# Gate groups of the last head group run between its query groups, block of columns by block of columns

## The edit

The last head group's gate groups are ordered by column block. The first four (all four heads of columns 128 to 639) run ahead of the query groups; the other eight run one behind each of the first eight query groups, with a further attention item behind each. The weights of a group are now taken from its kind and head group and not from a running count. GpSimd's product waits for the gates of its own columns. The event "end" 8 now stands behind the twelfth gate group, which follows the eighth query group.

```diff
-    for j in range(4):
+
+    def gate(j, g, c0, n):
+        ev.append(("gate", num["c"], num["m"], j, g, c0, n))
+        num["c"] += 1
+        num["m"] += 1
+
+    for j in range(3):
         for g in range(4):
             for c0, n in GATE_BLOCKS:
-                ev.append(("gate", num["c"], num["m"], j, g, c0, n))
-                num["c"] += 1
-                num["m"] += 1
+                gate(j, g, c0, n)
                 attend(1, False)
         ev.append(("end", 2 + 2 * j))
         for i in range(1, 10):
             tok("q", j, i)
-            attend(1 if j < 3 else 2, True)
+            attend(1, True)
         ev.append(("end", 3 + 2 * j))
-    flush(len(pending)) if len(pending) < 3 else flush(2)
+
+    gates = [(g, c0, n) for c0, n in GATE_BLOCKS for g in range(4)]
+    for g in gates[0:4]:
+        gate(3, *g)
+        attend(1, False)
+    for i in range(1, 10):
+        tok("q", 3, i)
+        attend(1, True)
+        if i < 9:
+            gate(3, *gates[3 + i])
+            if i == 8:
+                ev.append(("end", 8))
+            attend(1, False)
+        if len(pending) == 2:
+            flush(2)
+        attend(1, False)
+    ev.append(("end", 9))
     while pending:
         flush(2)
     attend(len(items), True)
...
+        loaded = []
+
         def group(c, blk, lhsT, rhs, cols=512):
-            if c in (0, AFTER[0], AFTER[1], AFTER[2], AFTER[3], AFTER[4], AFTER[5], AFTER[6], AFTER[7], AFTER[8]):
+            if blk not in loaded:
+                loaded.append(blk)
                 pe.wait_ge(wa_ld[blk % 3], 16 * (blk // 3 + 1))
...
+                blk = {"k": 0, "v": 1, "q": 3 + 2 * j}[kind]
...
+                blk = 2 + 2 * j
...
-                pool.wait_ge(gt_dve, 12 * (jj + 1))
+                pool.wait_ge(gt_dve, 12 * (jj + 1) if jj < 3 else 36 + 4 * min(qc0 // 512 + 1, 3))
```

More of the change, by code:

```diff
@@ L636, in values @@
             ins.then_inc(PV_pe, 1)
-        blk = 0
         for ev in EV:
@@ L674, in tensor_engine @@
                 values(ev[1])
-            else:
-                blk += 1
         pe.wait_ge(att_pool, NI)
```

## What the kernel has to compute

```python
h = x @ w_in
q, k, v, g = jnp.split(h, [ATTN_WIDTH, ATTN_WIDTH + KV_WIDTH, ATTN_WIDTH + 2 * KV_WIDTH], axis=-1)
q = partial_rope(q.reshape(B, T, N_HEADS, HEAD_DIM), pos)   # and k
...
s = jnp.einsum('bcqkgd,bclkd->bckgql', qb, kb) * scale      # keys of chunks c-2, c-1, c
p = sink_probs(s, sink)
o = jnp.einsum('bckgql,bclkd->bcqkgd', p, vb).reshape(B, S, ATTN_WIDTH)
y = (o * jax.nn.silu(g)) @ w_out
x = layer_norm(ALPHA * x + y)
```

## The kernel as it stood

| what | value |
|---|---|
| median of three runs | 1275.16 us |
| the profiled execution's own time | 1274.75 us |
| its span (slowest core) | 1273.7 us |
| PE busy | 1139.8 us, 89% |
| DVE busy | 601.4 us, 47% |
| ACT busy | 444.3 us, 35% |
| POOL busy | 348.1 us, 27% |
| share of TensorE in the chain that ended last | 76% |
| DMA, mean over the span | 104 GB/s |

### Its profile

One profiled execution on the slowest core, in us unless ns is written; L12 is line 12 of the kernel. 1 busy time (PEld: TensorE's weight loads), 2 busy tenths in 40 slices (PEclk: granted clock), 3 DMA queues, 4 the chain that ended last, 5 costly groups with the idle time before them and its releaser, 6 DMA issues.

```text
span 1273.7 us, 20873 instructions; the slowest of 8 cores (1265.5 to 1273.7 us)
## 1 busy us (share of the span) xinstructions
PE 1139.8 (89%) x7152; PEld 625.8 (49%) x7152; DVE 601.4 (47%) x1118; ACT 444.3 (35%) x919; POOL 348.1 (27%) x333
## 2 busy tenths in 40 slices
PE   1979989989899877699999999999999999459996
PEld 1534444444444433344456666666666666324442
DVE  0320137647557655387761222322223226369996
ACT  1211135345345455223232122222222222256674
POOL 1210012112122222200000344433344338024564
PEclk9999989989999988699999999999999999769998
DMA  8695792344225130884338699775677756961234
GB/s 124 113 153 79 109 126 29 47 65 58 39 39 67 20 49 1 169 223 162 133 83 135 94 135 138 117 123 90 96 104 114 117 90 113 148 195 76 109 108 165
DMA packets 104147, 132.41 MB, mean 104 GB/s; under 512 B 6414, under 2 KB 93070, under 8 KB 98990
## 3 DMA queue, kind: packets, MB, share of 16 engines
q0 software_dynamic: 66288, 69.54, 41.1%
q1 hardware_dynamic: 37756, 61.54, 16.4%
HBM read 172.03 MB, written 29.70 MB: 158 GB/s over the span
## 4 chain that ended last, share of the span: by engine, by line
PE 76%; DVE 8%; issue 6%; DMA 6%; ACT 3%; POOL 0%; DVEq 0%; SPq 0%; ACTq 0%; POOLq 0%
PE psA L597 25%; PE pC L700 10%; PE pg L717 9%; PE pa L717 9%; PE pb L717 9%; PE pc L729 5%; DMA cs<-cst 2%; PE pE L785 2%; DMA xb<-xcat 2%; DVE zt L1177 2%; PE pS L614 2%; DVE x32e L970 1%; PE pOD L632 1%; DMA ck<-ck 1%; PE psT L646 1%
## 5 line engine op out<-in xcount | busy, mean ns | idle before, releaser
L597 PE MATMUL psA<-W,B 128*128 128x512 bf16 x896 | 217.9, 402 | 4.6 <-DVE SG L1056 2.4
L597 PEld LDWEIGHTS psA<-W,B 128*128 128x128 bf16 x896 | 89.0, 103 | 119.7 <-issue 33.9
L1276 POOL TENSOR_TENSOR E<-cmask,wpolys 128x1152 bf16<-128x1152 bf16 x64 | 133.7, 2120 | 0.4
L597 PE MATMUL psA<-B,W 128*128 128x512 bf16 (+1 forms) x768 | 131.0, 326 | 2.4 <-DVE SG L1056 2.4
L717 PE MATMUL pa<-x1T,cw 128*128 128x368 bf16 (+1 forms) x768 | 125.8, 316 | 0.3 <-issue 0.3
L717 PE MATMUL pb<-x1T,cw 128*128 128x368 bf16 (+1 forms) x768 | 125.8, 316 | 0.0
L717 PE MATMUL pg<-x1T,cw 128*128 128x368 bf16 (+1 forms) x768 | 125.8, 316 | 0.0
L785 PE MATMUL pE<-Wk,G 128*128 128x512 bf16 x512 | 113.1, 383 | 3.7 <-DVE x32e L970 2.3
L1245 POOL TENSOR_TENSOR B<-og,SG 128x256 bf16<-128x256 f32 (+1 forms) x76 | 48.1, 632 | 200.4 <-DVE og L1082 166.1
L700 PE MATMUL pC<-W,B 128*128 128x512 bf16 x432 | 97.7, 384 | 2.5 <-POOL B L1245 2.5
L717 PEld LDWEIGHTS pb<-x1T,cw 128*128 128x128 bf16 x768 | 74.7, 97 | 42.2
(11 more groups left out here) (137 smaller groups left out, 1436.0 us busy)
## 6 DMA issues: line engine op xcount, KB each, us to landing
cw<-cwin POOLq DMA_DIRECT2D x16, 1536.0 KB, 18.6
W<-wina POOLq DMA_DIRECT2D x10, 2048.0 KB, 19.9
x32c<-xcat SPq DMA_DIRECT2D x9, 1024.0 KB, 6.7
x1s<-x32c SPq DMA_DIRECT2D x9, 1024.0 KB, 4.7
x32e<-x1s SPq DMA_DIRECT2D x8, 1024.0 KB, 6.0
y_p<-x32e SPq DMA_DIRECT2D x8, 1024.0 KB, 3.9
W<-waout POOLq DMA_DIRECT2D x3, 2048.0 KB, 18.5
xb<-xcat POOLq DMA_DIRECT2D x10, 512.0 KB, 6.8
```

Of the source, the lines that this page charges most:

```text
L597: ins = pe.matmul(psA[c % 2][:, 0:cols], lhsT=lhsT(kk), rhs=rhs(kk), start=(kk == 0), stop=(kk == 15))
L1276: pool.tensor_tensor(out=E4[k % NE][:], in0=cmask[:].unsqueeze(1).broadcast_to([128, 36, 32]), in1=wpoly[:, k, :].unsqueeze(2).broadcast_t ...
```

## A guess before measuring

TensorE was taken to set the pace; filling its gaps would save 15 us, but nearly all of that becomes a wait for weights, plus 1 to 2 us of clock: about +2 us, so 1277 us, range 1268 to 1285.

## Measured

Run time went up by 1.7%.

The changed kernel takes 1299.62 us (median of five), the kernel before 1274.04 us in the same comparison: ratio 1.0174, interval 1.0156 to 1.0193. Two of the five executions (1367 and 1487 us) fell in a slower state, in which the cores of one die show a lower granted clock; the ratios here leave such executions out, and the other three took 1295.9, 1298.5 and 1299.6 us. It is slower by about 22 us (by the ratio) to 26 us (by the medians), where 1277 us was forecast.

What follows compares the result with a forecast made beforehand.

Steps and rivals of the forecast that it cites:

- 1 to 2 us of lower clock: Behind TensorE's wait for the last output weight tile, the clock was to cost 1 to 2 us more.
- the first term: Last head group's attention: filling TensorE's gaps with gate groups was to end it near 512 instead of 527.6 us.
- The second: Output projection: last weight tile lands near 540 us, so nearly the whole 15 us gain turns into waiting.
- the queueing of two loads: Software queue: second output weight tile's load starts near 494 us, the last tile's behind it, 31 us for both.
- The gap-filling step: Eight gate groups fill TensorE's gaps: four rounds of 11.6 us and four of 9.3 us, from 405.7 us.
- one back-to-back wait: Attention items in the rounds: about 1.0 us each, 2.3 us as second of a pair.
- The end of attention: Behind query tile nine at 493 us, six items instead of eight, ending near 512 instead of 527.6 us.
- The wait for weights: Output projection: second tile's load hangs on the last gate, last tile's follows, landing near 540 us; gain becomes waiting.
- the collision with the 5 MB of norm rows and inputs: Loads issued when attention ends take 15 us and two thirds of the engines, delaying the last weight tile.
- The way named for a slower kernel: Load starts 9 us behind the last gate, not 6, and VectorE's reciprocals stretch narrow rounds: 1282 us; slower overall: 0.33.

## Review

### Why the prediction was wrong

The main cause is in two halves. One: the change puts divisions that run on ScalarE (logarithm and exponential) between gate groups whose tanh needs another table. Table loads went from two to ten, 1.28 us each, with the next exponentials queued behind them and TensorE waiting up to 5.4 us. The last head group's attention, from its first gate group to the output projection, took 150.3 us instead of 139.7. With these divisions on VectorE and nothing else changed the kernel took 1283.7 us instead of 1299.6 and that stretch 136.3 us; with the gates' tanh replaced by a function of the same table, and the divisions left where they were, 1285.3 us and 135.2 us. Two: the load of the last output weight tile was issued behind the last flush and two items' work, 8.7 us ahead of the output projection and not 14.8, so that more of it fell together with the 5 MB that SyncE loads as attention ends, and TensorE waited 13.1 us for it. With that issue put right behind the last query group, and nothing else changed, the kernel took 1284.6 us. With both, the divisions moved and the load issued sooner, it took 1272.3 us, just below the 1275.0 us of before (ratio 0.998).

The forecast was a sum of three terms: attention 15.6 us shorter, a wait of about 16 us for the last weight tile (landing at 540 us, needed at 539.6 - 15.6 = 524 us), and 1 to 2 us of lower clock behind it, together about +2 us. Measured were +10.6, +13.1 and +2.6 us, less the 5.0 us that came back later. So it is the first term that failed, by 26 us. The second came out near its size although its main reason, the queueing of two loads, did not hold; that is luck.

Point by point:

- The gap-filling step: eight gate groups put into TensorE's gaps, one in each of eight rounds of a query group, a gate group and three attention items, make "four rounds of 11.6 us and four of 9.3 us", 83.6 us together. This step failed. The eight rounds took 106.3 us (405.62 to 511.87). The forecast priced TensorE's work and one back-to-back wait, and left out ScalarE, whose order of functions the change alters most. The table loads could have been foreseen: the trace of before had just two in this attention, since each item behind a gate group is divided on VectorE; the new order breaks that separation. Tables are not all of the miss: with the divisions off ScalarE and the load issued sooner the rounds still took 92.0 us, the four wide ones 44.0 us (46.4 forecast) and the four narrow ones 48.1 us (37.2 forecast). There the sum also left out that TensorE waits for VectorE, 5.2 us in one piece for the copy of transposed queries. So even without the two losses attention became 3.3 us shorter, not 15.6. The Trainium skill, ScalarE: Activation LUTs, in "What ACT_TABLE_LOAD costs", gives 1.283 us for a load, which the trace repeats (1283 ns mean), and with a drain 2.66 us for a switch. The drain isn't seen here, and the measurement decides: the load begins at 477.54 us, right at the end of the activation before it (477.11 + 0.42), and the tanh follows 0.02 us after the load's end.
- The end of attention: the forecast had it at 512 us, 22.7 us behind the start of the ninth query group (405.7 + 83.6 = 489.3 us), with two items fewer behind that group. From that start to the output projection it was 28.4 us before and is 26.3 us; with both causes removed it is 26.6 us. So two items fewer brought 2 us and not 5.7; the chain of flush, exponentials, division and product at the end stays. This miss of 3.6 us has nothing to do with tables.
- The wait for weights: the forecast had nearly the whole gain turn into it, because the second tile's load hangs on the last gate and the last tile's load queues behind it. The wait came, 13 us for that last tile, but the queueing was not its reason. The second tile was issued at 508.98 us and landed 15.8 us later, 4.6 us before the last tile was issued at all. The order on GpSimd, which was not looked at, decided: two items stood ahead of the issue before, and now the second of them stands behind a flush. What the prediction had right is the collision with the 5 MB of norm rows and inputs, of which it gave two thirds of the engines to SyncE (68.9% in the trace after). But it priced GpSimd's queue at 7.7 us per MB throughout. In the trace after it took 6.6 us per MB alone (0.61 MB in 4 us) and 27 us per MB in that company (0.15 MB in 4 us), so what counts is how much of the tile has moved before the company comes.
- The way named for a slower kernel, 1282 us: a load that starts later and narrow rounds stretched by VectorE's reciprocals. Both places were right, and the sizes too small. The reciprocals are not what made the changed kernel slower, for with four more of them that stretch of attention got 14 us shorter; that VectorE holds the narrow rounds up all the same, as above, is the part of it that stands.

### What to carry to other kernels

Before two streams of work are interleaved, list the functions that ScalarE will run in the new order: each change of table costs its load and delays whatever is queued behind it. Then list, for every load whose issue sits in an engine's program, what now stands ahead of it, and count its lead back from the first use; a lead that was enough is lost without a single operation changing, and what it costs depends on the traffic that the late part of the load meets. A gap on one engine is worth its length only if the work put there has no in-order neighbour with another need.

### What the runs showed of the hardware

The same load took very different times on cores that run the same program. In the profiled execution the output projection began at 537 to 538 us on cores 0, 2, 5 and 6, which waited 12.8 to 13.5 us for the tile, and at 532 to 533 us on cores 1, 3, 4 and 7, which waited 2.3 to 4.1 us. In that execution each pair 0/1, 2/3, 4/5, 6/7 has one of either kind. The transfers of core 0 and of core 1 (GB/s in 40 slices, then the tile's time from issue to landing):

```profile
GB/s 210 206 205 210 210 154 66 0 0 0 0 0 0 26 0 0 0 0 0 0 26 170 205 195 161 147 154 170 146 138 149 151 143 151 152 175 198 246 256 336
...
W<-waout POOLq DMA_DIRECT2D x1, 2048.0 KB, 33.6
```

```profile
GB/s 208 182 82 19 3 0 0 0 0 0 22 0 0 0 0 52 128 203 194 197 206 210 206 210 205 210 205 209 304 261 262 283 258 243 227 251 263 266 237 313
...
W<-waout POOLq DMA_DIRECT2D x1, 2048.0 KB, 24.1
```

The first covers 520 to 545 us, the second 515 to 545. Core 1 issued 5 us sooner (524.41 us) and moved the tile at about 207 GB/s until its SyncE loads joined at about 536 us, when 1.8 MB of the 2.1 had moved. Core 0 came down to about 150 GB/s after its first 2 us, and had moved 1.5 MB when its own SyncE loads joined. That one neighbour slows the other was not isolated in a run: with the divisions left on ScalarE and one table for both functions, cores 6 and 7 both waited, 14.2 and 13.0 us.

A change of table showed as 1.28 us for the load of the tanh's table, with no gap on either side. The lower clock costs less than it seems to. The five query groups that followed a long wait took 25.4 us together (6.01, 4.48, 5.90, 4.50 and 4.54, at granted clocks of 0.59 to 0.80) where 18.2 us is usual, 7.3 us more; but the four of before (20.0 us where 14.5 is usual) already cost 5.5 us more. So the clock's part in the 10.6 us by which attention got longer is about 2 us; most of it is TensorE's waits there, 26.2 us before and 35.8 us after.
